# Attentions b and c: the probabilities scaled on GpSimd, half of the transposed blocks copied by VectorE, the bias transfers issued by SyncE

**Profiler page.** How to read it: one execution, slowest core, us unless ns; L and a number is a source line. 1 busy time by engine, 2 the same in 40 slices (tenths; PEclk the granted TensorE clock), 3 DMA queues, 4 the chain that set the end, 5 groups by cost and what they waited for, 6 DMA issues and landing times.

```text
span 3119.8 us, 40047 instructions
## 1 busy us (share of the span) xinstructions
PE 3027.5 (97%) x15372; PEld 1965.7 (63%) x15516; DVE 1790.2 (57%) x3290; ACT 928.5 (30%) x1472; POOL 1547.0 (50%) x788
## 2 busy tenths in 40 slices
PE   8999999899999999998999999999999999999998
PEld 6888686688667887886778444455545444444444
DVE  6433398635653433014621999689995456655564
ACT  2001214623661012114222322343333332223222
POOL 5664268955015666466456443345644333443342
PEclk9998799999999999999999999999999999999999
DMA  3222122122332223222122434355555765556551
GB/s 146 108 81 96 44 108 71 26 97 71 132 139 108 108 85 125 95 81 102 55 108 101 183 139 157 149 229 216 202 202 228 243 215 203 191 198 215 208 193 57
DMA packets 139991, 429.99 MB, mean 138 GB/s; under 512 B 8800, under 2 KB 79584, under 8 KB 116704
## 3 DMA queue, kind: packets, MB, share of 16 engines
q1 hardware_dynamic: 125376, 353.40, 31.8%
q10 hardware_dynamic: 7200, 68.68, 5.3%
q0 software_dynamic: 7296, 6.31, 0.9%
HBM read 358.10 MB, written 73.40 MB: 138 GB/s over the span
## 4 chain that ended last, share of the span: by engine, by line
PE 86%; POOL 5%; DVE 4%; issue 3%; DMA 1%; ACT 1%; SPq 0%; DVEq 0%; ACTq 0%; POOLq 0%
PE bank L1140 13%; PE bank L1141 13%; PE bank L1142 13%; PE bank L691 4%; PE bank L692 3%; PE bank L694 3%; POOL rpb_tiles L2459 3%; PE bank L952 3%; PE bank L947 3%; PE bank L948 3%; PE bank L721 3%; PE bank L722 2%; PE bank L749 2%; PE bank L726 2%; PE bank L743 2%
## 5 line engine op out<-in xcount | busy, mean ns | idle before, releaser
L2504 POOL TENSOR_TENSOR work<-ring,work 128x4096 bf16<-128x4096 f32 x64 | 582.8, 9106 | 791.7 <-ACT work L1589 791.7
L1140 PE MATMUL bank<-work 128*128 128x512 bf16 x2005 | 761.1, 380 | 5.7 <-DVE work L2345 2.7
L1141 PE MATMUL bank<-work 128*128 128x512 bf16 x2005 | 761.4, 380 | 3.3 <-ACT work L1600 1.0
L1142 PE MATMUL bank<-work 128*128 128x512 bf16 x1990 | 755.6, 380 | 2.3
L2528 POOL CAST w_parts<-ring 128x1024 fp32r<-128x1024 f32 (+3 forms) x212 | 231.6, 1092 | 652.9 <-DMA ring<-in_wstream 150.6
L2530 POOL TENSOR_TENSOR w_parts<-ring,w_parts 128x1024 fp32r<-128x1024 f32 (+3 forms) x212 | 511.5, 2413 | 17.0
L2345 DVE TENSOR_TENSOR work<-hF,work 128x512 bf16<-128x512 f32 x128 | 307.8, 2405 | 252.5 <-ACT work L1674 249.4
L1142 PEld LDWEIGHTS bank<-work 128*128 128x128 bf16 x2048 | 200.6, 98 | 242.4 <-issue 1.4
L1140 PEld LDWEIGHTS bank<-work 128*128 128x128 bf16 x2048 | 200.7, 98 | 238.7 <-issue 4.7
L1141 PEld LDWEIGHTS bank<-work 128*128 128x128 bf16 x2048 | 200.6, 98 | 234.6 <-issue 1.4
L2313 DVE SCALAR_TENSOR_TENSOR work<-const,work 128x256 f16<-128x256 f32 x512 | 299.1, 655 | 30.0 <-PE bank L1164 29.8
(11 more groups left out here) (424 smaller groups left out, 4942.2 us busy)
## 6 DMA issues: line engine op xcount, KB each, us to landing
ring<-in_wstream SPq DMA_DIRECT2D x128, 2048.0 KB, 7.7
hidden<-hF ACTq DMA_DIRECT2D x32, 1024.0 KB, 3.9
gates<-work ACTq DMA_DIRECT2D x16, 2048.0 KB, 8.8
hF<-hidden SPq DMA_DIRECT2D x32, 1024.0 KB, 7.1
work<-gates SPq DMA_DIRECT2D x32, 1024.0 KB, 10.2
rpb_tiles<-in_rpb POOLq DMA_DIRECT2D x192, 16.0 KB, 2.3
work<-rpb_tiles POOLq DMA_DIRECT2D x24, 128.0 KB, 4.4
ring<-in_wstream SPq DMA_DIRECT2D x5, 512.0 KB, 4.0
```

The lines of the kernel that those rows point to most:

```text
L1140: pe.matmul(out, a(0), b(0), start=(start and k == 0), stop=False)
L1141: pe.matmul(out, a(0), b(1), start=False, stop=False)
L1142: mm = pe.matmul(out, a(1), b(0), start=False, stop=(stop and k == n - 1))
L2504: nc.gpsimd.tensor_tensor(SPLIT[:, p, 1, :], ring[:, p, :], SPLIT[:, p, 0, :], ALU.subtract).then_inc(lo, 1)
```

**Timings so far.**

| | before |
|---|---|
| median time of 3 runs | 3107.7 us (3103.99 to 3108.32) |
| profiled execution, span | 3119.8 us |
| TensorE busy | 3027.5 us (97%) |
| VectorE busy | 1790.2 us (57%) |
| ScalarE busy | 928.5 us (30%) |
| GpSimd busy | 1547.0 us (50%) |
| attention b, in the trace | about 512 to 609 us |
| attention c, in the trace | about 800 to 926 us |

**Reference program.**

```python
# attention b (dsa_mixer): keys chosen by an indexer, head size 64
logits = jnp.einsum("qhd,qkhd->qhk", q_b, k_sel).astype(jnp.float32) * scale
logits = jnp.where(valid[:, None, :], logits, -jnp.inf)
p = jax.nn.softmax(logits, axis=-1).astype(v_sel.dtype)
...
return (o * jax.nn.silu(z)) @ w_out

# attention c (mla_mixer): dense, chunk-causal, head size 96 for q and k
logits = jnp.einsum("bqhd,bshd->bhqs", qb, k).astype(jnp.float32) * scale
logits = jnp.where(mask[None, None], logits, -jnp.inf)
p = jax.nn.softmax(logits, axis=-1).astype(v.dtype)
return jnp.einsum("bhqs,bshd->bqhd", p, v)

# second block, neighbourhood attention: uses a relative position bias
bias = rpb[:, dr_idx][:, :, dc_idx]
```

**Change tried.** GpSimd takes the scaling of the probabilities in both attentions, tile by tile. VectorE makes only the reciprocals, and copies the second transposed block of each step out of PSUM; ScalarE copies the first. Attention b has six buffers of probabilities, c has four as before. Several semaphores become common to both attentions, so waits in c count from an offset. The 192 bias transfers are issued by SyncE behind the load of the second slot of b's output weights. GpSimd makes the first of the eight chunks of b's output weights ahead of attention b and the other seven behind it; in c it makes the first chunk after the scaling of tile 56 (its high part) and of tile 58 (its low part), and the others behind the attention.

```diff
--- before.py
+++ after.py
@@ -330,7 +330,7 @@
         class Attention:
 
 
-            def __init__(self, at, p_at, dim, q, k, v, z, bias, scale, tag, k_at=None):
+            def __init__(self, at, p_at, dim, q, k, v, z, bias, scale, tag, k_at=None, p_more=None):
                 self.dim, self.alone = dim, dim * 2 > P
                 self.rounded = {"b": b_out_rounded, "c": c_out_rounded}[tag]
                 self.q, self.k, self.v, self.z, self.bias, self.scale, self.tag = q, k, v, z, bias, scale, tag
@@ -340,7 +340,11 @@
                 self.qF = area(at, self.buffers, S)
                 self.kF = area(at + 1024 if k_at is None else k_at, self.buffers, S)
                 self.pT = area(at + 2048, 2, S)
-                self.p = area(p_at, NT, S)
+                self.before = {"b": 0, "c": 8 * NT}[tag]
+                self.weights = [area(p_at + S * j, S) for j in range(4)]
+                if p_more is not None:
+                    self.weights += [area(p_more + S * j, S) for j in range(2)]
+                self.held = len(self.weights)
                 st = small[:, 0:48].rearrange("p (u s t) -> p u s t", u=2, s=6)
                 self.mx, self.nm, self.sum, self.rcp = (st[:, :, j, :] for j in range(4))
 
@@ -364,6 +368,10 @@
                     return x[0:self.dim, h % 4, :]
                 return x[64 * (h % 2):64 * (h % 2) + 64, h // 2 % 2, :]
 
+            def p(self, n):
+
+                return self.weights[n % self.held][:, 0:(self.place(n)[1] + 1) * P]
+
             def turned_p(self, n):
 
                 return self.pT[:, n % 2, :] if n % 4 < 2 else rs[:, n % 2, :]
@@ -385,7 +393,7 @@
                           lambda t, w: B_QK[:, t, w * P:(w + 1) * P],
                           lambda t, w: B_QK[:, t, 1024 + w * P:1024 + (w + 1) * P],
                           lambda t, h: B_V[:, t, h * 64:(h + 1) * 64],
-                          B_Z, lambda qt, n: B_BIAS[:, qt, 0:n], 64 ** -0.5, "b")
+                          B_Z, lambda qt, n: B_BIAS[:, qt, 0:n], 64 ** -0.5, "b", p_more=28800)
         C_MASK = area(2048, S)
         C_ROW = area(2560, S)
         FILL_ROW = rs[:, 1, :]
@@ -500,6 +508,18 @@
                 sp.dma_start(key_gain[0:C_NOPE, j:j + 1], rows_d[0:1, c_qk:c_qk + C_NOPE].rearrange("a d -> d a"))\
                     .then_inc(signal("rows_in"), 16)
             peer = FIRST["peer"]
+
+            def arrange_bias():
+
+                for v in range(3):
+                    qc, kc = (0, 16, 48)[v], (0, 8, 32)[v]
+                    for r in range(8):
+                        for h in range(NA_HEADS):
+                            near = rpb_d[h, qc:qc + 16, (7 - r) * 64:(15 - r) * 64].rearrange(
+                                "p (k c) -> p k c", c=64)[:, :, kc:kc + 32]
+                            sp.dma_start(rpb_tiles[h, v, 16 * r:16 * r + 16, :].rearrange("p (k c) -> p k c", c=32),
+                                         near).then_inc(signal("n_rpb_arranged"), 16)
+
             for n, (name, m) in enumerate(LOADS):
                 if n == 0:
                     continue
@@ -507,6 +527,8 @@
                     sp.wait_ge(slot_used[n % 2], n // 2)
                 k = WORDS.get((name, m), SLOT)
                 sp.dma_start(ring[:, n % 2, 0:k], wstream[FIRST[name] + m][:, 0:k]).then_inc(slot_full[n % 2], 16)
+                if (name, m) == ("b_out", 1):
+                    arrange_bias()
                 if (name, m) == ("a_out1", 0):
                     for v in range(3):
                         qc, kc = (0, 16, 48)[v], CONST["colmask"][0] + (0, 8, 32)[v]
@@ -800,7 +822,8 @@
 
                 turned, moved, biased = (signal(a.tag + x) for x in ("_qk_turned", "_qk_moved", "_biased"))
                 scored, scaled = signal(a.tag + "_scored"), signal(a.tag + "_scaled")
-                p_turned, p_moved = signal(a.tag + "_p_turned"), signal(a.tag + "_p_moved")
+                p_turned = signal(a.tag + "_p_turned")
+                p_moved = signal(a.tag + "_p_moved"), signal("p_moved_by_dve")
                 summed, o_taken = signal(a.tag + "_pv_summed"), signal(a.tag + "_o_taken")
                 ada_at = ada_steps(modulated)
 
@@ -825,15 +848,16 @@
                 def turn(n):
                     pe.wait_ge(scaled, n + 1)
                     if n >= 2:
-                        pe.wait_ge(p_moved, n - 1)
+                        pe.wait_ge(p_moved[n % 2], (a.before if n % 2 else 0) + n // 2)
                     for kt in range(a.place(n)[1] + 1):
                         mm = pe.transpose(bank[:, 4 + n % 2, kt * P:(kt + 1) * P],
-                                          a.p[:, n % 4, kt * P:(kt + 1) * P], ident)
+                                          a.p(n)[:, kt * P:(kt + 1) * P], ident)
                     mm.then_inc(p_turned, 1)
 
                 def values(s):
                     w, qt = s // NT, s % NT
-                    pe.wait_ge(p_moved, 2 * s + 2)
+                    pe.wait_ge(p_moved[0], s + 1)
+                    pe.wait_ge(p_moved[1], a.before + s + 1)
                     if qt == 0 and w:
                         pe.wait_ge(o_taken, w)
                     for kt in range(qt + 1):
@@ -1426,8 +1450,8 @@
 
             def attention(a):
                 turned, moved = signal(a.tag + "_qk_turned"), signal(a.tag + "_qk_moved")
-                weighed, p_turned, p_moved = (signal(a.tag + x) for x in ("_weighed", "_p_turned", "_p_moved"))
-                shifted, summed = signal(a.tag + "_shifted"), signal(a.tag + "_pv_summed")
+                p_turned, p_moved = signal(a.tag + "_p_turned"), signal(a.tag + "_p_moved")
+                shifted, weighed, summed = signal("rows_shifted"), signal("rows_weighed"), signal(a.tag + "_pv_summed")
 
                 def move_qk(w):
                     for i, (b, x) in enumerate(((2, a.qF), (3, a.kF))):
@@ -1436,9 +1460,9 @@
                                        scale=key_gain[0:a.width, 0:1] if a.alone and i else 1.0).then_inc(moved, 1)
 
                 def exps(n):
-                    u, j, size = n // 4 % 2, n % 4, (a.place(n)[1] + 1) * P
-                    act.wait_ge(shifted, n // 2 + 1)
-                    act.activation(a.p[:, j, 0:size], a.p[:, j, 0:size], ACT.Exp, scale=a.row_scale(n),
+                    u, j = n // 4 % 2, n % 4
+                    act.wait_ge(shifted, a.before + n // 2 + 1)
+                    act.activation(a.p(n), a.p(n), ACT.Exp, scale=a.row_scale(n),
                                    bias=a.nm[:, u, j:j + 1], accum_out=a.sum[:, u, j:j + 1]).then_inc(weighed, 1)
 
                 def move(n):
@@ -1458,7 +1482,6 @@
                         exps(2 * s + 3)
                     if s >= 0:
                         move(2 * s)
-                        move(2 * s + 1)
                     for w in a.units_at(s):
                         move_qk(w)
                     if s >= NT and s % NT == 2:
@@ -1969,18 +1992,19 @@
                 v.tensor_copy(B_BIAS[:, 0, 0:P], diag)
 
             def attention(a, modulated=()):
-                scored, biased, shifted = (signal(a.tag + x) for x in ("_scored", "_biased", "_shifted"))
+                scored, biased, shifted = signal(a.tag + "_scored"), signal(a.tag + "_biased"), signal("rows_shifted")
                 p_turned, summed, o_taken = (signal(a.tag + x) for x in ("_p_turned", "_pv_summed", "_o_taken"))
-                weighed, scaled = signal(a.tag + "_weighed"), signal(a.tag + "_scaled")
+                weighed, inverted = signal("rows_weighed"), signal("sums_inverted")
+                p_moved = signal("p_moved_by_dve")
                 ada_at = ada_steps(modulated)
 
                 def bias(n):
                     qt, u, j = a.place(n)[1], n // 4 % 2, n % 4
                     size = (qt + 1) * P
                     dve.wait_ge(scored, n + 1)
-                    if n >= 4:
-                        dve.wait_ge(p_turned, n - 3)
-                    v.tensor_tensor_reduce(out=a.p[:, j, 0:size], in0=bank[:, n % 2, 0:size],
+                    if n >= a.held:
+                        dve.wait_ge(p_turned, n - a.held + 1)
+                    v.tensor_tensor_reduce(out=a.p(n), in0=bank[:, n % 2, 0:size],
                                            in1=a.bias(qt, size), scale=1.0, scalar=-3.0e38, op0=ALU.add,
                                            op1=ALU.max, accum_out=a.mx[:, u, j:j + 1]).then_inc(biased, 1)
 
@@ -1991,14 +2015,18 @@
                     v.scalar_tensor_tensor(out=a.nm[:, u, j:j + 2], in0=a.mx[:, u, j:j + 2], scalar=-1.0,
                                            in1=a.row_scale(n, 2), op0=ALU.mult, op1=ALU.mult).then_inc(shifted, 1)
 
-                def scale(s):
+                def invert(s):
                     n = 2 * s
-                    u, j, size = n // 4 % 2, n % 4, (a.place(n)[1] + 1) * P
-                    dve.wait_ge(weighed, n + 2)
-                    order(v.reciprocal(a.rcp[:, u, j:j + 2], a.sum[:, u, j:j + 2]))
```

(74 more changed lines are left out.)

**Outcome.** The edit cost 1.8% of the run time.

| | before | after |
|---|---|---|
| median time | 3108.0 us (3104.0 to 3113.9, 4 runs) | 3163.4 us (3156.0 to 3173.0, 4 runs) |
| ratio, with 95% interval | | 1.0182 (1.0154 to 1.0210), a loss of 1.8% |
| profiled execution, span | 3119.8 us | 3167.8 us |
| start of attention b | 512.5 us | 517.0 us |
| attention b, to the first product of its output projection | 99.7 us | 116.2 us |

The lower rows are read from the traces by the start of the first transposes of queries and keys (L812 before, L835 after) and of the first product of the output projection. They add up to the 48.0 us between the two profiled executions: 4.5 + 16.5 - 1.6 + 29.7 - 1.1. So the loss lies in the two attentions, and most of it in c.

What follows compares the result with a forecast made beforehand. Around the change the prediction saw the chain of waits in GpSimd (104 us), with attention b ending at nearly the same time. Terms: -3.65 - 2 + 1 = -4.65 us, giving 3103 us, range 3090 to 3118.

Steps and rivals of the forecast that it cites:

- The GpSimd work fits beside the attention: Both attentions: GpSimd scaling estimated at 1.4 us for 512 columns, some 57 us per attention, which fits beside 92.
- Two microseconds in b, one in c, by the buffers: Attentions: last tile of a wide step about 2 us later; six buffers cover b (-2 us), c has four (+1 us).
- TensorE idles 7.9 us in b, so that is to be gained: Attention b: TensorE busy 84.1 of 92 us, so at most 7.9 us to be had; in c 3.3.
- The wait for the first weight chunk goes, -3.65 us: Start of b's output projection: TensorE's wait goes with the chunk made earlier and the transfers on SyncE, -3.65 us.
- The strongest way to the other side: each shift held up by GpSimd, 3127 us: Both attentions: GpSimd delays shifts and exponentials, 0.4 us in 64 steps, 26 us less 6 gained, about 3127; slower chance 0.23.

Runs made afterwards that it cites:

- small filler: Changed kernel plus 5 unread TensorE products of the identity per unit, ahead of the waits for the 384-column tiles: 3148.7 us, ratio 1.0126.

**Why the prediction was wrong.**

The forecast was 3103 us, a small gain; measured were 3163.4, a loss of 1.8%. The cause is the length of GpSimd's scaling operations inside the serial loop of each step. With VectorE scaling again and all else as changed, the kernel took 3101.0 us against 3104.7 before; with GpSimd still scaling but only the first 128 columns of each tile, the others left unscaled (0.64 us an operation in place of 0.66 to 1.56), it took 3106.1 us.

- **"The GpSimd work fits beside the attention."** This is the step that failed. The sum took 57 us of GpSimd for an attention of 92 us and charged nothing for it. The estimate of the work was low (1.4 us for 512 columns, measured 1.56; 57 us an attention, measured 138.8 / 2 = 69.4) but that is the small error. An engine that is busy 62% of b and 49% of c hides its work only if nobody waits for it. Here the scaling stands between exponential and transpose: a pair of 512-column tiles takes 3.11 us, where VectorE took 2 x 0.48. Over the four widths it is 2 x (1.56 + 1.24 + 0.92 + 0.66) = 8.8 us in a unit of four steps against 2 x (0.48 + 0.42 + 0.38 + 0.28) = 3.1, so 5.6 us a unit and 45 us in each attention if nothing hid it. Measured were 29.7 us more in c and 16.5 in b. TensorE's transposes waited 14.8 us for GpSimd's scaling in b and 19.4 in c; for VectorE's they had waited 3.4 and 2.3. The GPSIMD Engine Reference of the Trainium skill, section 3.1 on elementwise work, states that using VectorE for elementwise work stays the rule; the trace agrees, with 1563 ns against 483.

- **"Two microseconds in b, one in c, by the buffers."** The order of b and c was right, the sizes were not: +1 us was forecast for c and it lost 29.7; -2 us for b, besides the 3.65 us that the projection had waited, and it lost 16.5 in spite of these 3.65, so some 20 without them. I had counted the delay once per attention, as if the last tile alone saw it. In c it came at each step. With four buffers a step's bias waits for the transposes of the step two before it, and VectorE's queue holds the next reciprocal behind that bias, so GpSimd can't begin a step while the former one is still being transposed. Putting the reciprocals first took c from 155.9 to 142.9 us and the whole to 3140.5 us, with b unchanged (116.9). The queue was there before too, but then it held back 2 x 0.48 us of scaling and not 3.11. In b, with six buffers, the bias waited for the scores and no longer for a buffer, and the order of the queue cost nothing; there the loss is that TensorE's next scores stand behind the transposes in its program, and the transposes wait until GpSimd has scaled.

- **"TensorE idles 7.9 us in b, so that is to be gained."** TensorE's idle time is no store of gains when its waits get longer: from the first transposes to the output projection it rose from 99.7 - 86.9 = 12.8 us, the 3.65 among them, to 116 - 99.5 = 16.5. And the waiting brought a second loss: the operations themselves were busy 99.5 us in place of 86.9 in b, and 133.8 in place of 120.7 in c. Here is a part of one unit of b in the changed kernel by windows of 1 us (us, length, then PE and PEld, DVE, ACT, POOL busy, clock, DMA share, GB/s), and below it two TensorE pieces of that stretch by the timeline:

```profile
585.00:586.00 1.00, 0.55 (x3) 0.31 (x3) 0.19 (x2) 0.68 (x3) 1.00 (x2) 1.00 0.22 39
586.00:587.00 1.00, 0.39 (x3) 0.31 (x3) 0.00 (x0) 1.00 (x3) 1.00 (x2) 1.00 0.17 25
587.00:588.00 1.00, 1.00 (x12) 0.74 (x12) 0.56 (x1) 0.94 (x4) 1.00 (x1) 0.94 0.17 24
588.00:589.00 1.00, 1.00 (x6) 0.35 (x5) 0.23 (x1) 0.00 (x0) 1.00 (x2) 0.50 0.21 32
589.00:590.00 1.00, 1.00 (x6) 0.69 (x5) 0.78 (x6) 0.17 (x1) 0.72 (x2) 0.50 0.22 41
590.00:591.00 1.00, 1.00 (x6) 0.67 (x6) 0.15 (x1) 1.00 (x4) 1.00 (x2) 0.50 0.13 17
591.00:592.00 1.00, 1.00 (x14) 0.83 (x14) 1.00 (x2) 0.58 (x2) 0.09 (x1) 0.85 0.11 16
592.00:593.00 1.00, 1.00 (x7) 0.46 (x6) 0.39 (x2) 0.00 (x0) 0.00 (x0) 1.00 0.14 22
```

```profile
588.68 2.13 PE L853 MATMUL bank<-const,work 128*128 128x128 f32 x8
...
590.74 1.13 PE L866 MATMUL bank<-work 128*64 128x128 f32 x12
```

- **"The wait for the first weight chunk goes, -3.65 us."** Right: at the start of b's output projection TensorE no longer waits for GpSimd, and with VectorE scaling again b took 93.3 us where it had taken 99.7. Part of it was given back ahead of b, where TensorE waited 4.68 us for its first transposes and not 2.35. The extra chunk runs beside VectorE's last work before the attention, and one of its operations grew from 0.19 to 1.68 us (durations of one line in ns, min/median/max):

```profile
L1948 DVE TENSOR_SCALAR small<-small x2: 196/937/1678, 509.6 to 812.8; 128x64 f32<-128x64 f32 x2
```

- **"The strongest way to the other side: each shift held up by GpSimd, 3127 us."** The direction was right and the mechanism wrong. The shift is VectorE's small operation of 2 columns that the exponentials of a step wait for; the changed kernel's, all 64 (durations in ns, min/median/max):

```profile
L2015 DVE SCALAR_TENSOR_TENSOR small<-small x64: 160/161/163, 521.1 to 965.9; 128x2 f32<-128x2 f32 x64
```

  The 0.97 us of before had been met beside a subtraction of GpSimd with two inputs. In the changed kernel no shift was held up, 163 ns at most, though only 12 of the 64 ran beside a scaling, which reads one tensor, and 7 of them wholly inside one. With the reciprocals first 25 shifts ran inside a scaling and 12 of those took 0.29 us; all 64 took 14.1 us in place of 10.3, 1.9 us of this by one shift that ran beside the subtraction of a weight chunk. That is far below the forecast hold-up of 0.4 us in each of 64, 26 us. So 3127 us came nearer to the measured time by accident; the loss it leaves out is GpSimd's own time in each step.

- **The copies** that VectorE took from ScalarE had no term in the sum, and by the whole time they need none: with them back on ScalarE the kernel took 3160.6 us.

What stays open: after reciprocals first and the small filler the kernel still took 3135.7 us, with 14.0 us more than before in b and 15.0 in c, of which the unread products can be a large part (12.4 and 11.7 us of TensorE). That GpSimd's length makes the loss as a whole is shown by the run with 128 columns; how much of it is waiting, how much the order of VectorE's queue and how much the lower clock was not separated. Nor was it tried to give c six buffers.

**What to carry to other kernels.**

Before work is moved to an idle engine, find whether it stands in a loop that another engine waits on. If it does, its price is up to the difference of the two durations in every lap (45 us an attention here, of which 16.5 and 29.7 were measured), and the idle share of the receiving engine says nothing. Look also at what stands in front of the operation that releases it, in its in-order queue: a short reciprocal behind a waiting bias cost c 13 us. And where TensorE idles in laps of a few microseconds, price the waits with the lower clock behind them.

**What the hardware showed that was not expected.**

GpSimd's scaling by a per-row factor took 0.60, 0.92, 1.24 and 1.56 us for 128, 256, 384 and 512 columns where nothing held it up, so 2.5 ns a column ((1563 - 602) / 384) and some 0.28 us fixed; VectorE took (483 - 283) / 384 = 0.52 ns a column for the same.

Where the two engines met, it was GpSimd that was held up. From the timeline of the changed kernel, the first three lines in b, the last two in c:

```profile
584.10 5.54 POOL L2488 TENSOR_SCALAR work<-work,small 128x384 f32<-128x384 f32 x4 [1.77 <-DVE small L2022]
...
584.86 0.16 DVE L2015 SCALAR_TENSOR_TENSOR small<-small 128x2 f32<-128x2 f32 x1
...
589.91 1.18 POOL L2488 TENSOR_SCALAR work<-work,small 128x128 f32<-128x128 f32 x2 [0.28 <-DVE small L2022]
...
915.12 1.56 POOL L2488 TENSOR_SCALAR work<-work,small 128x128 f32<-128x128 f32 x2 [1.66 <-DVE small L2022]
...
915.53 0.68 DVE L1797 TENSOR_TENSOR rest<-hF,c_out_rounded 128x512 fp32r<-128x512 f32 x1
```

A pair of 128-column scalings took 1.18 us by itself and 1.56 us with VectorE's subtraction of 512 columns, which reads two tensors from SBUF, in its middle. The subtraction took its usual 0.68 us; the second scaling, which began inside it, took 0.98 us in place of 0.60. This is so in all five such pairs of c, and it is why the mean for 128 columns is 0.66. The shift at 584.86 also reads two tensors from SBUF; it ran wholly inside GpSimd's work in its usual 0.16 us. SBUF — State Buffer of the Trainium skill, "SBUF: two separate sides", says that a VectorE operation with two SBUF inputs and a GpSimd operation that reads SBUF exclude each other for a whole instruction, whichever starts first. The trace agrees for the second scaling, and for the shift beside GpSimd's two-input subtraction (0.97 us in place of 0.16, before); for the shift at 584.86 it does not, and there the measurement decides.

TensorE's clock also differs between executions ahead of the change. In the indexer of attention b, 300 to 400 us into the execution, the profiled kernel before and, with VectorE scaling again, the changed one (columns as above):

```profile
350.00:360.00 10.00, 10.00 (x18) 5.32 (x17) 4.48 (x8) 3.90 (x9) 0.00 (x0) 0.50 0.00 0
```

```profile
350.00:360.00 10.00, 10.00 (x28) 4.98 (x27) 8.81 (x15) 7.52 (x14) 0.00 (x0) 1.00 0.00 0
```

So b began at 512.5 us in the one and at 498.6 in the other, with the same instructions up to there but for the chunk. What sets this clock was not found. The profiled execution of the changed kernel has the slow stretch too (mean clock 0.83 from 300 to 400 us in both), so those two compare like with like; the runs with VectorE scaling, with 128 columns and with added TensorE work don't have it. That is why the stages are compared here by their own lengths, and not by where they end.
